# Hyena's second output in channel rows, x2 and its gate left unturned in the projections, the bias folded into the filter

## The diff under test

In the projections x2 becomes a segment of its own, and x2 and `zb` are no longer turned: both stay in channel rows, are multiplied there by one DVE operation a block, and are stored as rows. In the Hyena stage the second order of each block is put out in channel rows at once: the matmuls have the data as weights and the inverse matrix `ia` as the moving operand, eight products of 128 columns a bank in place of four of 256. The 32 transposes behind every second convolution go. The bias is no longer a product of its own on GpSimd: bias times norm is added to the filter's first place in `ya`, ahead of its second pass, so `energy` and the norm move from behind the last part of the data to the front of each convolution, and the two DMA writes of that row wait for them. For the second order, four small products a convolution also give the norm as a column, and DVE multiplies it in together with the gate. The diff, cut to its core:

```diff
     "zaT": (KT, P, SEQ), "gaT": (KT, P, SEQ), "gbT": (KT, P, SEQ),
-    "hy": (3 * KT, N1, N2, P), "zb": (KT, N1, N2, P),
+    "hy": (2 * KT, N1, N2, P), "x2T": (KT, P, SEQ), "zbT": (KT, P, SEQ),
     "o": (2, NCH, P, H, CH),
     "yT": (KT, P, SEQ), "aT": (P, SEQ), "bounce_f": (2, P, N2, 2, CB), "bounce_i": (2, P, N2, 2, CB),
 }
...
     ("q", "qk", H, COL_Q), ("k", "qk", H, COL_K), ("v", "v", H, COL_V), ("za", "plain", KT, COL_ZA),
-    ("hy", "hy", 3 * KT, COL_HY), ("zb", "plain", KT, COL_ZB), ("ga", "plain", KT, COL_GA), ("gb", "plain", KT, COL_GB))
+    ("hy", "hy", 2 * KT, COL_HY), ("x2", "hy", KT, COL_HY + 2 * D), ("zb", "plain", KT, COL_ZB), ("ga", "plain", KT, COL_GA), ("gb", "plain", KT, COL_GB))
 PASS = [(name, kind, b, col + b * P) for name, kind, n, col in SEGMENTS for b in range(0, n, 2)]
 NPASS = len(PASS)
 STEPS_IN = [(h,) + x for h in range(2) for x in PASS]
...
     h, name, kind, b, col = step_of(s)
-    n = {"k": len(chunks_of(s)), "v": len(chunks_of(s)), "hy": N2 // 2, "zb": N2 // 2}.get(name, 0)
+    n = {"k": len(chunks_of(s)), "v": len(chunks_of(s)), "hy": N2 // 2}.get(name, 0)
     return [range(i, min(i + 4, n)) for i in range(0, n, 4)]
 
 
...
-                    if name in ("za", "ga", "gb"):
-                        finished(sp, s, m)
+                    if name in ("za", "x2", "zb", "ga", "gb"):
+                        if name == "zb":
+                            sp.wait_ge(gated[m], gates_before[s + 1])
+                        else:
+                            finished(sp, s, m)
                         sp.dma_start(T[name + "T"][b][:, h * HALF:(h + 1) * HALF], latents(s, m)).then_inc(S["late_out"] if s == NSTEP - 1 else chan_out[s % 2][m], 16)
                     if name in ("k", "v"):
                         sp.wait_ge(side_read["act" if name == "k" else "dve"], read_count["turn", s, m, len(groups_of(s)) - 1])
                         a = 0 if name == "k" else 1
                         sp.dma_start(T["NV"][here, :, b:b + 1, a:a + 1, :].rearrange("c p h a t -> p c (h a t)"), tok[:, m, 0:n, :]).then_inc(tok_out[m], 16)
-                    if name in ("hy", "zb"):
-                        sp.wait_ge(side_read["act" if name == "hy" else "dve"], read_count["turn", s, m, len(groups_of(s)) - 1])
-                        sp.dma_start(split_rows(T[name][b], h), tok[:, m, 0:N2 // 2, :]).then_inc(tok_out[m], 16)
+                    if name == "hy":
+                        sp.wait_ge(side_read["act"], read_count["turn", s, m, len(groups_of(s)) - 1])
+                        sp.dma_start(split_rows(T["hy"][b], h), tok[:, m, 0:N2 // 2, :]).then_inc(tok_out[m], 16)
                     if name == "k":
                         sp.wait_ge(side_read["act"], read_count["diag", s, m, 0])
                         sp.dma_start(T["KK"][here, b:b + 1, :, :, :].rearrange("c h q j i -> (h q j) c i"), kkd[:, m, 0:n, :]).then_inc(kk_out[m], 16)
...
@@ -945,13 +949,10 @@
                     h, name, _, b, _ = step_of(s)
                     if name != "zb":
                         return
-                    if step_of(s - 1)[1] == "zb":
-                        sp.wait_ge(side_read["dve"], read_count["turn", s - 1, m, len(groups_of(s - 1)) - 1])
-                    elif h:
-                        old = first_step(0, "zb") + KT // 2 - 1
-                        sp.wait_ge(side_read["dve"], read_count["turn", old, m, len(groups_of(old)) - 1])
-                    sp.wait_ge(tok_out[m], 16 * tok_dmas[s - KT // 2 + 1])
-                    sp.dma_start(x2[:, m, :, :], split_rows(T["hy"][2 * KT + b + m], h)).then_inc(gate_in[m], 16)
+                    wait(sp, gated[m], gates_before[s])
+                    own = s - KT // 2
+                    sp.wait_ge(chan_out[own % 2][m], 16 * chan_stores(own))
+                    sp.dma_start(x2[:, m, :], T["x2T"][b + m][:, h * HALF:(h + 1) * HALF]).then_inc(gate_in[m], 16)
 
                 def inverse_load(i):
                     for m in range(2):
...
                         return
                     b += m
-                    weights = cw[name]
+                    weights = cw["hy" if kind == "hy" else name]
+                    b += 2 * KT if name == "x2" else 0
                     count = 3 if kind == "hy" else 5
                     out = latents(s, m).rearrange("p (r t) -> p r t", t=ROW)
                     for j in taps:
@@ -1237,21 +1239,19 @@
 
                 def take(s, m):
                     h, name, kind, b, _ = step_of(s)
-                    if name not in ("v", "zb"):
+                    if name == "zb":
+                        finished(dve, s, m)
+                        dve.wait_ge(gate_in[m], 16 * (h * (KT // 2) + b // 2 + 1))
+                        dve.tensor_tensor(latents(s, m), latents(s, m), x2[:, m, :], ALU.mult).then_inc(gated[m], 1)
+                    if name != "v":
                         return
                     wait(dve, tok_out[m], 16 * tok_dmas[s])
-                    if name == "v":
-                        dve.wait_ge(rooted, h + 1)
-                    else:
-                        dve.wait_ge(gate_in[m], 16 * (h * (KT // 2) + b // 2 + 1))
+                    dve.wait_ge(rooted, h + 1)
                     for n, group in enumerate(groups_of(s)):
                         use_ready(dve, "turn", s, m, n)
                         src = side_of("turn", s, m, n)[:, 0:len(group) * P].rearrange("p (c t) -> p c t", t=P)
-                        if name == "v":
-                            c0 = h * (HALF // CH) + chunks_of(s)[0]
-                            factor = nk[:, c0 + group.start:c0 + group.stop, b + m].unsqueeze(2).broadcast_to([P, len(group), P])
-                        else:
-                            factor = x2[:, m, group.start:group.stop, :]
+                        c0 = h * (HALF // CH) + chunks_of(s)[0]
+                        factor = nk[:, c0 + group.start:c0 + group.stop, b + m].unsqueeze(2).broadcast_to([P, len(group), P])
                         dve.tensor_tensor(tok[:, m, group.start:group.stop, :], src, factor, ALU.mult).then_inc(side_read["dve"], 1)
 
                 def norms(s, m):
...
                         for g in group:
-                            piece = every_eighth(s, m, g) if name in ("hy", "zb") else chunk(s, m, own[g])
+                            piece = every_eighth(s, m, g) if name == "hy" else chunk(s, m, own[g])
                             last = pe.transpose(bank[:, (g % 4) * P:(g % 4 + 1) * P], piece, ident[:, :])
                         last.then_inc(filled, 1)
                     if kind == "qk":
...
                     use(*[("O", t - 1, 2 * c), ("O", t - 1, 2 * c + 1)])
+                if t < STEPS and c == 0:
+                    use(("S", t, 0))
                 if t == STEPS and c == 1:
                     use(*[("W", 0, n) for n in range(4, 8)])
                 if t < STEPS and c:
                     use(*[("D", t, 4 * (c - 1) + i) for i in range(4)])
-            if t and t % 2 == 0:
-                use(*[("Z", t // 2 - 1, n) for n in range(8)])
             if t < STEPS:
                 use(*[("D", t, 12 + i) for i in range(4)])
-                plan.extend([("S", t, 0), ("T", t, 0), ("T", t, 1), ("T", t, 2), ("T", t, 3)])
-                reads.extend([("T", t, 0), ("T", t, 1), ("S", t, 0)])
+                use(*[("T", t, i) for i in range(2)])
+                plan.extend([("T", t, 2), ("T", t, 3)])
                 for h in range(PAIR):
                     for x, n in (("X", h), ("T", h + 1), ("I", h - 1), ("R", h), ("M", h)):
                         if 0 <= n < PAIR and (x, n) == ("T", 1):
...
                             for back in range(2):
-                                dst = T["bounce_f"][t % 2, back:P:2, 4 * c:4 * c + 4, r, :]
-                                sp.dma_start(dst, ya[64 * r:64 * r + 64, 4 * c:4 * c + 4, back, :]).then_inc(f_written, 16)
+                                n = slice(4 * c + (1 if c == 0 and r == 0 else 0), 4 * c + 4)
+                                dst = T["bounce_f"][t % 2, back:P:2, n, r, :]
+                                sp.dma_start(dst, ya[64 * r:64 * r + 64, n, back, :]).then_inc(f_written, 16)
+
+                def shifted_writes(t):
+                    sp.wait_ge(shifted, 2 * t + 2)
+                    for back in range(2):
+                        sp.dma_start(T["bounce_f"][t % 2, back:P:2, 0, 0, :], ya[0:64, 0, back, :]).then_inc(f_written, 16)
+
+                def bias_load(t):
+                    sp.dma_start(bias[:, :], T["hy_bias"][0][t % 2:t % 2 + 1, t // 2 * CB:(t // 2 + 1) * CB].broadcast_to([P, CB])).then_inc(bias_in, 16)
...
+                    if t:
+                        read(sp, "O", t - 1, PAIR - 1)
                     if t and o == 0:
-                        read(sp, "Z", cb - 1, 6)
-                        read(sp, "Z", cb - 1, 7)
                         sp.dma_start(T["yT"][2 * cb - 2:2 * cb, :, :].rearrange("h p t -> p h t"), yt).then_inc(y_stored, 16)
```

(144 more changed lines are left out.)

16 lines of the change are left out of this document (7 added, 9 removed).

## What the kernel has to compute

```python
def short_conv(u, w, rows, row_len):
    bsz, _, ch = u.shape
    k = w.shape[0]
    pad = k // 2
    r = jnp.pad(u.reshape(bsz, rows, row_len, ch), ((0, 0), (0, 0), (pad, pad), (0, 0)))
    out = r[:, :, 0:row_len] * w[0]
    for j in range(1, k):
        out = out + r[:, :, j:j + row_len] * w[j]
    return out.reshape(bsz, rows * row_len, ch)

def project(h, w_in):
    z = h @ w_in
    points = [int(s) for s in np.cumsum(PROJ_SIZES)[:-1]]
    return dict(zip(PROJ_NAMES, jnp.split(z, points, axis=-1)))

def hyena_filters(seqlen, lp):
    ...
    full = jnp.concatenate([h[:, 0], jnp.zeros((1, 2, HY_DIM), f32), h[:0:-1, 1]], axis=0)
    full = full * lax.rsqrt(jnp.sum(full * full, axis=0, keepdims=True) + EPS)
    return jnp.fft.rfft(full, axis=0)

def long_conv(u, hf, bias):
    seqlen = u.shape[1]
    uf = jnp.fft.rfft(u, n=2 * seqlen, axis=1)
    y = jnp.fft.irfft(uf * hf[None], n=2 * seqlen, axis=1)[:, :seqlen]
    return y + u * bias

def hyena(p, lp, rows, row_len):
    '''Hyena order 2: z = v; z = x1 * (h1 * z); z = x2 * (h2 * z); then SiLU gate path.'''
    f32 = jnp.float32
    seqlen = p['hy_v'].shape[1]
    u = short_conv(jnp.concatenate([p['hy_v'], p['hy_x1'], p['hy_x2']], axis=-1),
                   lp['hy_conv_w'], rows, row_len) + lp['hy_conv_b']
    v, x1, x2 = jnp.split(u.astype(f32), 3, axis=-1)
    hf = hyena_filters(seqlen, lp)
    bias = lp['hy_bias'].astype(f32)
    z = x1 * long_conv(v, hf[:, 0], bias[0])
    z = x2 * long_conv(z, hf[:, 1], bias[1])
    return z * jax.nn.silu(p['z_b'].astype(f32))

def merge(p, o_a, o_b, lp):
    dt = p['g_a'].dtype
    y_a = o_a.astype(dt) @ lp['w_pa']
    y_b = o_b.astype(dt) @ lp['w_pb']
    m = jax.nn.sigmoid(p['g_a']) * y_a + jax.nn.sigmoid(p['g_b']) * y_b
    return m @ lp['w_out']

```

## Where the time went without the edit

| | us |
|---|---|
| time, median of 3 | 4163.44 |
| lowest and highest | 4159.42, 4169.43 |
| the profiled execution, its own time | 4165.86 |
| its span | 4164.1 |
| PE busy | 4033.0 (97%) |
| PEld busy | 2528.0 (61%) |
| DVE busy | 2773.3 (67%) |
| ACT busy | 1215.4 (29%) |
| POOL busy | 1769.2 (42%) |

### Its profile

The page is one execution under the profiler, slowest core; times in us unless marked ns, Lnnn a source line. Parts: engine busy times, 40 slices in busy tenths (PEclk is TensorE's granted clock), DMA queues, the critical chain, the costliest instruction groups (busy, mean ns, idle before and its releaser), DMA issues. The chain is left out here.

```text
span 4164.1 us, 75281 instructions
## 1 busy us (share of the span) xinstructions
PE 4033.0 (97%) x29523; PEld 2528.0 (61%) x29523; DVE 2773.3 (67%) x4294; ACT 1215.4 (29%) x2587; POOL 1769.2 (42%) x1498
## 2 busy tenths in 40 slices
PE   6999999999999999999998999989999998999998
PEld 4455544444444444444445999976666665888887
DVE  5667855542447786887644777757776777668766
ACT  5112111111211211112113666655555654010000
POOL 1322233332233334333335666635454545455653
PEclk8999999999999999999999999999999999999999
DMA  8233222223242442324336898748676878746542
GB/s 284 80 86 105 85 89 82 81 91 117 88 156 82 127 117 78 111 81 121 121 106 187 261 260 245 230 124 231 213 232 215 244 229 265 253 162 212 197 151 98
DMA packets 480697, 655.76 MB, mean 157 GB/s; under 512 B 82897, under 2 KB 373657, under 8 KB 470493
## 3 DMA queue, kind: packets, MB, share of 16 engines
q1 hardware_dynamic: 431898, 518.82, 40.2%
q0 software_dynamic: 26448, 104.86, 7.9%
q10 hardware_dynamic: 22002, 27.27, 2.0%
HBM read 438.04 MB, written 212.81 MB: 156 GB/s over the span
## 5 line engine op out<-in xcount | busy, mean ns | idle before, releaser
L1546 PE MATMUL proj_b<-shared_S,proj_tw 128*128 128x512 f32 x1920 | 848.1, 593 | 0.0
L1546 PEld LDWEIGHTS proj_b<-shared_S,proj_tw 128*128 128x128 f32 x1920 | 360.4, 190 | 432.6 <-issue 431.9
L1546 PE MATMUL proj_b<-shared_A,shared_wt 128*128 128x512 f32 x1280 | 576.9, 593 | 6.6 <-PEq L161 6.6
L874 POOL TENSOR_TENSOR proj_tw<-shared_wt 128x512 f32<-128x512 f32 x80 | 115.9, 1449 | 881.1 <-PE proj_b L1546 821.7
L1546 PEld LDWEIGHTS proj_b<-shared_A,shared_wt 128*128 128x128 f32 x1280 | 243.7, 191 | 310.6 <-issue 310.2
L1546 PE MATMUL proj_b<-shared_A,proj_tw 128*128 128x512 f32 x640 | 289.6, 595 | 4.2 <-DVE proj_u L1188 4.2
L1546 PE MATMUL proj_b<-shared_S,shared_wt 128*128 128x512 f32 x640 | 290.1, 596 | 0.0
L1091 ACT ACTIVATE proj_v<-proj_b 128x512 f32<-128x512 f32 x80 | 47.8, 597 | 662.3 <-PE proj_b L1546 662.3
L1183 DVE TENSOR_TENSOR proj_u<-proj_b,proj_u 128x512 f32<-128x512 f32 x80 | 55.2, 691 | 275.0 <-PE proj_b L1546 274.9
L1546 PEld LDWEIGHTS proj_b<-shared_A,proj_tw 128*128 128x128 f32 x640 | 122.0, 191 | 159.0 <-issue 150.4
L888 POOL TENSOR_TENSOR proj_tw<-shared_wt,proj_tw 128x512 f32<-128x512 f32 x80 | 117.1, 1463 | 212.6 <-PE proj_b L1546 212.5
(11 more groups left out here) (417 smaller groups left out, 8979.4 us busy)
## 6 DMA issues: line engine op xcount, KB each, us to landing
shared_wt<-in_w_in_dram POOLq DMA_DIRECT2D x80, 1024.0 KB, 6.0
scratch_bounce_f<-tail_first SPq DMA_DIRECT2D x128, 256.0 KB, 4.5
bridge_region<-scratch_bounce_f SPq DMA_DIRECT2D x32, 1024.0 KB, 7.5
scratch_bounce_i<-fft_yi SPq DMA_DIRECT2D x64, 512.0 KB, 3.5
fft_second<-scratch_bounce_i SPq DMA_DIRECT2D x32, 1024.0 KB, 8.6
scratch_hy<-shared_hA SPq DMA_DIRECT2D x48, 512.0 KB, 2.6
delta_ring_kq<-scratch_KQ SPq DMA_DIRECT2D x88, 256.0 KB, 4.3
delta_ring_nv<-scratch_NV SPq DMA_DIRECT2D x84, 256.0 KB, 5.0
```

Of the source, the lines that this page charges most:

```text
L874: pool.tensor_tensor(T3, w[:, hi, second], w[:, lo, second], ALU.subtract).then_inc(combined, 1)
L1546: last = pe.matmul(bank[:, :], weights[:, k, :], aa[operand][:, k, :], start=(k == 0), stop=(k == KH - 1))
```

## Expected

TensorE was taken to bound both changed stages, so its records were counted: -33.1 - 14.7 + 10.1 + 2 + 8 - 4 + 4 = -27.7 us, so 4136 us, between 4120 and 4151.

## On the chip

The edit saved 1.3% of the run time.

The changed kernel takes 4112.57 us (median of 4, 4109.45 to 4117.02) against 4166.43 us for the kernel before on the same chip: a ratio of 0.9873, 95% interval 0.9856 to 0.9891, or 54 us less. The profiled execution has a span of 4107.7 us, 56.4 less than before.

A forecast was written before the change was run, and what follows sets the result against it.

The forecast's parts named there:

- the first one: Projections and Hyena stage: TensorE bounds both, without a gap or waiting only a few microseconds, so its records are counted.
- The transposes of the projections: Projections: 256 of the 800 transposes go, at 0.129 us each, 33.1 us less.
- The transposes of the results: Hyena stage: the transposes behind every second convolution go, 14.7 us less.
- Products of 128 columns in place of 256: Hyena outputs, four of eight convolutions: 256 records (57.8 us) become 512 at 0.133 us, 67.9 us, 10.1 more.
- The energy product in the open: Front of each Hyena convolution: the product costs its own 1.03 us, the old wait stays open, 8 us more.
- The column norms: Hyena stage: 32 short records added on TensorE, about 2 us more.
- Root and reciprocal gone from the spectrum part: Start of the spectrum parts: they hold TensorE roughly half a microsecond a convolution; leaving gives 4 us back.
- 4 us for VectorE near its limit and for the late first row: Projections' second half, DVE close to binding; filter's first row written only after energy, root and add: 4 us more together.
- The rival that was feared: Hyena convolutions: late norm chain holds back data bank copies 5 us each, eight times, giving 4176 us; slower had chance 0.03.

## Looking back

### Why the prediction saw only half the gain

The change took 54 us off (4166.43 to 4112.57 us, ratio 0.9873) where 28 were forecast. Some 26 us of it are the 256 transposes that left the projections, 14 us the 128 that left the Hyena stage, and both were foreseen. The main cause of the miss is that the spectrum parts of the Hyena stage became 19.0 us shorter (313.2 to 294.2 us) although TensorE does the same work in them, where 4 us were forecast. The step that failed is the first one: that TensorE waits only a few microseconds in the Hyena stage, so that its records can simply be counted. It stood idle for 41.8 of the stage's 786.9 us, and what it lost to stops in the spectrum parts was put at nothing.

Of the 19 us, 5.5 came from the norm leaving these parts. Some 11 of the other 13.5 are stops of TensorE, nine of ten without a semaphore that the profile shows, and what follows them; the last 2.5 are smaller delays that were not taken apart:

- Before, there were six such stops of 1.4 to 3.5 us with 10.5 us of idleness; the changed kernel has four, of 1.2 to 2.4 us, with 4.5 us. That is 6 us.
- Behind each of the three longest stops before, the granted clock fell to the lower of its two levels, 1.2 GHz, for 10.2 us in all; in the changed kernel it didn't fall in the first seven parts. At half the clock half of that time is lost, so this is an estimated 5 us.

Each stop stands beside a 16 KB fetch of instructions that begins after at least 4 us in which the DMA engines were full, mostly with the load of the next gate, and TensorE starts again 1.3 to 1.6 us after that fetch is done. The changed kernel has no transposes behind every second output, so that the gate's load for the even convolutions starts ahead of the spectrum part (2958.81 against 2959.41 us in the one looked at) and not 3 us into it (2996.80 against 2993.77). The three parts concerned (the third, fifth and seventh) gave 12.8 of the 17.6 us by which the first seven became shorter.

Two kernels show that the loads make the stops. With seven of the eight gate loads left out of the old kernel (GpSimd set the gate to one in their place), its first seven spectrum parts fell by 16.1 us (261.9 to 245.8) and its time by 16 us (ratio 0.9965, 0.9952 to 0.9978). With only the 128 transposes of the results left out of it, so that the gate's load moved from 3 us behind to 0.2 us ahead of the start of those three parts, they became 10.2 us shorter. The way back is weaker: with the changed kernel's gate loads all issued 3 us into the part, those three parts took back 3.9 of their 12.8 us; the eight rose by 9.5 us, but half of that is a wait for a store in the last, and the time went from 4112.6 to 4121.0 us with intervals that overlap.

Point by point:

- *The transposes of the projections, 33.1 us.* They gave 26.1 us; with this half of the change alone the projections were 28.0 us shorter. The term was priced at busy time over count, 0.129 us. But the last record of each short group of transposes overlaps the products that follow, and is counted with its whole latency of 0.273 us. The distance of their starts is 0.109 us, so that 256 are 28.0 us; a new wait of 1.4 us for VectorE takes some of it back.
- *The transposes of the results, 14.7 us.* Right: groups of 32 took 3.5 us, four of them 14.0 us. With these alone left out the kernel was 22 us faster, and 8.1 us of it lay in the first seven spectrum parts, the side effect that the sum lacked.
- *Products of 128 columns in place of 256, 10.1 us more.* Mis-sized for the same reason, the price coming from short groups in the DeltaNet stage. The timeline of the changed kernel has 32 records of 128 columns in the place of 16 of 256:

```profile
2929.02 3.84 PE L2773 MATMUL fft_b<-tail_ia,fft_second 128*128 128x128 f32 x32
2932.70 1.03 PE L2838 MATMUL fft_b<-fft_acc,fft_ones 128*128 128x256 f32 x4
2933.56 3.73 PE L2773 MATMUL fft_b<-tail_ia,fft_second 128*128 128x128 f32 x32
2937.13 0.38 PE L2762 MATMUL fft_b<-tail_fa,tail_u 128*128 128x256 f32 x1
```

  and that of the kernel before:

```profile
2971.68 3.62 PE L2755 MATMUL fft_b<-fft_second,tail_ia 128*128 128x256 f32 x16
2975.13 1.24 PE L2745 MATMUL fft_b<-tail_fa,tail_u 128*128 128x256 f32 x5
```

  From the second group's start to the next group's is 3.57 us, 0.112 each, and 16 of 256 columns took 3.45 us (0.216 each). Over 16 groups that is 2 us more, not 10: half the columns cost half the time, and no price of the twofold number of weight loads showed.
- *The energy product in the open, 8 us.* Right in kind and nearly in size. It costs 0.87 us at the front, 7 us over eight, and the wait ahead of the data's transposes stays, in the changed kernel as 1.15 us of idleness that ends with ScalarE's last copy:

```profile
2957.43 1.04 ACT L2407 ACTIVATE tail_first<-fft_b 128x512 f32<-128x512 f32 x1 [0.67 <-PE fft_b L2762]
2958.30 1.01 DVE L2591 COPY tail_first<-fft_b 128x512 f32<-128x512 f32 x1 [0.68 <-PE fft_b L2762]
...
2959.41 1.94 PE L2792 MATMUL fft_b<-tail_ident,tail_first 128*128 128x128 f32 x16 [1.15 <-ACT tail_first L2407]
```

  The trace names ScalarE, but VectorE's copy of the last bank ends later, at 2959.31 us. The column norms cost about 3 us in place of 2.
- *Root and reciprocal gone from the spectrum part, 4 us back.* Nearly right for itself: the first turn of work in each part (up to its second group of transposes) went from 6.55 to 5.87 us, 5.5 us over eight. With product, root and reciprocal put back the kernel took 4112.44 us, the same as the changed one, so that cost and gain of this move cancel. As the whole account of the spectrum parts it is the term that missed 15 us.
- *4 us for VectorE near its limit and for the late first row.* 1.4 us turned up in the projections, in one wait for VectorE in the second half that every trace with the changed projections has and none with the old; and 2.8 us once, at the first convolution, where `energy` waits for GpSimd's sums. Against that, a wait of 3.9 us for ScalarE's copies in the first data part went down to 0.6. The rival that was feared, 5 us a convolution because the copies of the data banks wait for the filter's writes, never came: that 0.6 us is TensorE's only wait for copies within the data parts.
- GpSimd's work on the gate was given no price, rightly: with its two multiplies of the old kernel left out, 143 us of its busy time, the ratio was 0.9995 (0.9985 to 1.0004).

So a stop can cost more than its length. Behind that of 3.5 us in the old kernel the granted clock was 0.84 in a window of 10 us, with products of 512 columns at 1057 ns in place of 587, and the turn of work that held it took 9.68 us in place of 4.25, 5.4 us more. Not every long stop had this after it: without GpSimd's multiplies the stop of 3.5 us at the same place had full clock behind it.

The Trainium skill, "Runtime: NRT & Kernel Launch", section "Instruction fetch mechanics", says that each engine's instruction memory is refilled in blocks of 16 KiB by a DMA queue of the sequencer's own, and that crossing into a new block costs one bump of a queue, mostly hidden. The traces agree on the block (16 KB records on an instruction queue), and on the cost for most fetches: in the eight spectrum parts before, 34 of 40 show no stop. The other six, all behind full DMA engines, stand beside stops of 1.4 to 3.5 us, and there the measurement decides.

The Trainium skill, "Perfetto Trace Analysis", section "Tensor Engine Instruction (MATMUL, LD_WEIGHTS)", says that the end of a TensorE record is an estimate and not observed. The traces fit that: transposes whose starts are 0.109 us apart are recorded at 0.273 us each, and a price built on ends was 18% too high for 256 of them.

What stays open: the fetch's own record is hardly longer beside a stop (0.9 to 1.4 us) than elsewhere in the stage (0.9 to 1.9 us), so what the full DMA engines delay is its beginning, and the trace doesn't show what holds that back. How many stops a given layout has changes with everything ahead of it (the projection half alone moved the untouched spectrum parts by 4.8 us). So part of the 19 us belongs to where the fetches happen to fall in this program, and that part is luck.

### What to carry to other kernels

Price short TensorE instructions by the distance of their starts in an unbroken run, not by busy time over count. In a program of tens of thousands of instructions, look for TensorE idle with "issue" as its releaser behind a full DMA share: bulk loads that nobody waits for can stop it. Here seven such loads cost about as much as the 128 transposes (16 us against 14), and where three of them were issued 3 us earlier some 10 us came back; whether smaller loads would do the same was not tried. When a change removes work ahead of such a load, ask where the load lands afterwards.

### What the runs showed of the hardware that was not expected

TensorE stopped for 1.2 to 3.5 us where the profile mostly shows nothing that it waited for, each time beside a 16 KB record on an instruction queue that began after 4 us of DMA share at 0.98 or more, and it started again 1.3 to 1.6 us after that record's end. The three longest such stops before were each followed by a stretch at the lower clock. Float32 products of 128 columns ran at 0.112 us a record against 0.216 for 256 columns, with a new weight load for each, so that no price of the loads showed.
